# First attention of a two-block kernel rebuilt on 64-row score tiles

### Which function is being tuned?

```python
proj = h @ w_in          # q, k, v of every branch, forget logits, 4096 gate columns
# stick-breaking (batch 0)
log_keep = where(strict, log_sigmoid(-z), 0); log_between = reverse_cumsum(log_keep) - log_keep
a = where(strict, exp(log_sigmoid(z) + log_between), 0);  y0 = a @ v
# dilated: three groups with their own windows and slopes (batches 1 to 3)
s = q @ k.T / 8 - slope * dist (masked);  lse = logsumexp(s);  p = exp(s - lse)
y1 = sum_g softmax_g(lse)[g] * (p_g @ v_g)
# forgetting (batch 4)
s = q @ k.T / 8 + cum[q] - cum[k];  y2 = softmax(masked s) @ v
# differential (batches 5 and 6: two components of 32 columns)
w = p[:, 0] - lam * p[:, 1];  y3 = rms_norm(w @ v) * (1 - lambda_init)
x = x + sum_n(sigmoid(gate_n) * (y_n @ w_branch[n])) @ w_out
```

### What does the change do?

Queries and keys keep two heads in the 128 partitions, and each score product reads 64 rows of them; the order alternates between the two halves. The sign of query and bias is turned, so one instruction adds the bias and takes the minimum per row. Probabilities of batches 1 to 4 are scaled by VectorE before they are turned. Values of batches 0 to 4 are the stationary operand, 64 columns wide, and give the output with channels on partitions; the three dilated groups add up in one PSUM bank. There are four score tiles, a rotation of four work banks, and a new order on all engines. The forget sums go through DRAM into a bias tile in place of two more rows of the query and key tiles. Only the differential branch is still turned at the end.

```diff
             def scores(b):
-                wait(pe, scores_out, b)
-                if b:
-                    wait(pe, pt_ready, 3 * b if b < 6 else 3 * 6)
...
-                for h in range(4):
-                    for t in range(TT):
-                        w = P * (t + 1)
...
-                        last = mm(out, q[:, h, toks], k[:, h, 0:w], start=True, stop=True)
+                banks = [att_bank(pe, "S", b, j) for j in range(3)]
+                q, k = q_n[:, b % 2], k_n[:, p % 2]
+                def part(h, t, s):
+                    rows = slice(HD * h, HD * h + HD)
...
+                    return mm(out, q[rows, s, t * P:(t + 1) * P], k[rows, s, 0:P * (t + 1)], start=True, stop=True)
...
             def pv(b):
+                if b < 5:
+                    for j, t, kt in ((0, 0, 0), (1, 1, 0), (2, 1, 1)):
+                        for h in range(4):
+                            out = y[HD * (h % 2):HD * (h % 2) + HD, (h // 2) * SEQ + t * P:(h // 2) * SEQ + (t + 1) * P]
+                            last = nc.tensor.matmul(out, v_n[:, p % 4, kt, h * HD:(h + 1) * HD], pt_n[:, j, h * P:(h + 1) * P],
+                                                    start=(b in (0, 1, 4) and j == 0 and h < 2), stop=False,
+                                                    skip_group_check=True)
...
             def scores_in(b):            # VectorE
+                for t, h in NSA_ROWS:
...
+                    v.tensor_tensor_reduce(s[:, lo:lo + w], src, add, 1.0, 3.0e38, ALU.add, ALU.min,
+                                           accum_out=negmax[:, b, 4 * t + h:4 * t + h + 1]).then_inc(probs_max, 1)
...
             def sticks_between():        # VectorE: scans of batch 0, then
+                k_out(1)
+                v.tensor_tensor(s_0[:], s_0[:], t, ALU.subtract).then_inc(sb_e, 1)
...
             # order on TensorE
-            for p in range(6):
-                product_t(q of p); few_rows if p == 0; product_t(k of p)
-                if p > 1: turn(p - 1)
-                product_n(v of p)
-                if p == 1: turn(0)
-                if p: pv(p - 1)
-                scores(p)
+            for p in range(4):
+                q_part(p, 0, 1)
+                if p == 2:
+                    pv(0)
+                k_part(p, 0, 1)
+                v_part(p, 0)
+                scores(p)
+                v_part(p, 1)
+                if p == 0:
+                    pe.wait_ge(wf_ready, 2)
+                    few_rows(wfh, wfl, 4, 4).then_inc(f_done, 1)
+                if p == 1:
+                    turn(0)
+            q_part(4, 0, 1); k_part(4, 0, 1); turn(1); v_part(4, 0); scores(4); pv(1); v_part(4, 1); turn(2)
+            q_part(5, 0); pv(2); q_part(5, 1); turn(3); k_part(5, 0); pv(3); k_part(5, 1); turn(4)
+            v_part(5, 0); scores(5); pv(4); v_part(5, 1)
+            # gates 0 to 3, in halves, with scores(6), turn(5), pv(5), turn(6), pv(6) between them
...
-            turn_ys(ys1, ys_turned, ys_ready)      # 16 transposes, 8 + 8 high and low parts
+            # 4 transposes of ysd, one high and one low part; those of batches 0 to 4 were taken straight from their banks
```

More of the change, by code:

```diff
@@ L129, with attention_work_banks @@
 NSA_WORK = nsa_work_banks()
+ATT_STEPS = (("S", 0), ("S", 1), ("T", 0), ("S", 2), ("S", 3), ("T", 1), ("S", 4), ("T", 2), ("T", 3), ("T", 4),
+             ("S", 5), ("S", 6), ("T", 5), ("T", 6), ("Y", 0))
+ATT_SLOT = (0, 1, 2, 3, 0, 1, 2)
+ATT_Y = (4, 5, 5, 5, 4, 5, 4)
+def attention_work_banks():
+    uses, freed = {}, [("norm_lo", KT)] * 4
+    n = 0
+    for stage, b in ATT_STEPS:
+        uses[stage, b] = []
+        for j in range(1 if stage == "Y" else 3):
+            uses[stage, b].append((n % 4,) + freed[n % 4])
+            freed[n % 4] = ("probs_max", 8 * b + (4, 6, 8)[j]) if stage == "S" else ("pt_ready", 3 * b + j + 1)
+            n += 1
+    return uses
+ATT_WORK = attention_work_banks()
 PAD = 136
@@ L344, in branch_bank, with att_bank, att_banks @@
                     (aux[:, 4, :], aux[:, 5, :], acc[0][:, :], acc[1][:, :])[m % 4])
+        def att_bank(engine, stage, b, j=0):
+            bank, what, count = ATT_WORK[stage, b][j]
+            engine.wait_ge({"norm_lo": norm_lo, "probs_max": probs_max, "pt_ready": pt_ready}[what], count)
+            return aux[:, bank, :]
+        def att_banks(stage, b):
+            return [aux[:, bank, :] for bank, what, count in ATT_WORK[stage, b]]
         def nsa_bank(engine, stage, b, j=0):
@@ L661, in _ @@
             load(io["strip"], stripsb[:], strip_io)
+            pool.wait_ge(probs_max, 8)
+            load(bias_b[:, 0], io["bias1"][2], bias_in[0])
+            pool.wait_ge(probs_max, 16)
+            load(bias_b[:, 1], io["bias1"][3], bias_in[1])
             pool.wait_ge(cum_out, 1)
[L664 to L669, removed]
+            load(io["cums"], cum[:, 0, :], cum_io)
+            pool.wait_ge(cum_io, 16)
+            pool.wait_ge(probs_turned, 3)
+            load(s_0[:, 0:4 * SEQ], io["cums"].rearrange("(a h) n -> a (h n)", a=1).broadcast_to([P, 4 * SEQ]), cum_in)
+            pool.wait_ge(probs_max, 24)
+            load(bias_b[:, 0], io["bias1"][4], bias_in[0])
+            pool.wait_ge(scores_done, 4)
+            g.memset(q_n[:, 1], 0.0).then_inc(q_zero, 1)
+            pool.wait_ge(probs_max, 32)
+            load(bias_b[:, 1], io["bias1"][5], bias_in[1])
+            pool.wait_ge(scores_done, 5)
+            g.memset(q_n[:, 0], 0.0).then_inc(q_zero, 1)
             pool.wait_ge(ro_sq, 1)
@@ L827, in q_out @@
                 act.wait_ge(mm_done, 3 * p + 1)
-                wait(act, scores_done, p - 1)
                 bank = acc[g % 2]
                 if p < 5:
[L831 to L844, removed]
+                    wait(act, scores_done, p - 1)
+                    a.activation(q_n[:, p % 2].rearrange("p s n -> p (s n)"), bank[:], ACT.Copy,
+                                 scale=-(HD ** -0.5) if p else HD ** -0.5).then_inc(acc_out[g % 2], 1)
+                    return
+                act.wait_ge(q_zero, 2)
+                for comp in range(2):
+                    for h in range(2):
+                        rows = slice(HD * h + 32 * comp, HD * h + 32 * comp + 32)
+                        ins = a.activation(q_n[rows, (p + comp) % 2].rearrange("p s n -> p (s n)"), bank[rows, :], ACT.Copy,
+                                           scale=-(32 ** -0.5))
+                ins.then_inc(acc_out[g % 2], 1)
             def v_out(p):
@@ new lines, in v_out, with sticks_log @@
+                wait(act, pv_done, p - 3)
+                a.activation(v_n[:, p % 4].rearrange("p t n -> p (t n)"), acc[g % 2][:], ACT.Copy).then_inc(acc_out[g % 2], 1)
+            def sticks_log():
+                t = pt_n[:].rearrange("p a n -> p (a n)")
+                act.wait_ge(probs_max, 8)
+                a.activation(t, s_0[:], ACT.Abs).then_inc(sb_l, 1)
+                act.wait_ge(sb_l, 1)
+                a.activation(t, t, ACT.Exp, scale=-1.0).then_inc(sb_l, 1)
+                act.wait_ge(sb_l, 2)
+                a.activation(t, t, ACT.Ln, bias=1.0).then_inc(sb_l, 1)
@@ new lines, in sticks_exp @@
+            def sticks_exp():
+                act.wait_ge(sb_e, 1)
+                a.activation(s_0[:], s_0[:], ACT.Exp).then_inc(probs_ready, 1)
+            def exps(b):
+                s = s_n[ATT_SLOT[b]]
+                for n, (t, h) in enumerate(NSA_ROWS):
+                    act.wait_ge(probs_max, 8 * b + n + 1)
+                    w = P * (t + 1)
+                    lo = h * P if t == 0 else 512 + h * SEQ
+                    ins = a.activation(s[:, lo:lo + w], s[:, lo:lo + w], ACT.Exp, scale=-1.0,
+                                       bias=negmax[:, b, 4 * t + h:4 * t + h + 1],
+                                       accum_out=rowsum[:, b, 4 * t + h:4 * t + h + 1])
@@ L872, in exps, with ys_hi_out @@
                 ins.then_inc(probs_ready, 1)
             def pt_out(b):
+                banks = att_banks("T", b)
+                wait(act, pv_done, b)
                 for j in range(3):
                     act.wait_ge(probs_turned, 3 * b + j + 1)
-                    a.activation(pt_b1[:, j, :], aux[:, (3, 4, 0)[j], :], ACT.Copy).then_inc(pt_ready, 1)
+                    a.activation(pt_n[:, j, :], banks[j], ACT.Copy).then_inc(pt_ready, 1)
+            def ys_hi_out(n):
+                act.wait_ge(pv_done, (1, 4, 5)[n])
+                a.activation(ysh1[:, 2 * n:2 * n + 2, :].rearrange("p s n -> p (s n)"), aux[:, (4, 5, 4)[n], :], ACT.Copy
+                             ).then_inc(ys_hi, 1)
@@ L879, in _ @@
             for p in range(6):
                 split_hi(act, 3 * p + 3)
-                q_out(p)
-                split_hi(act, 3 * p + 4)
-                if p == 0:
[L884 to L890, removed]
+                if p == 5:
+                    pt_out(3)
+                    split_hi(act, 3 * p + 4)
+                    q_out(p)
+                    pt_out(4)
```

(270 more changed lines are left out.)

149 lines of the change are left out of this document (59 added, 90 removed).

### What does the profiler show before the change?

One profiled execution on the slowest core, in us unless ns is written; L12 is line 12 of the kernel. 1 busy time (PEld: TensorE's weight loads), 2 busy tenths in 40 slices (PEclk: granted clock), 3 DMA queues, 4 the chain that ended last, 5 costly groups with the idle time before them and its releaser, 6 DMA issues.

```text
span 1271.1 us, 19069 instructions
## 1 busy us (share of the span) xinstructions
PE 1211.5 (95%) x7404; PEld 1071.3 (84%) x7404; DVE 775.4 (61%) x967; ACT 600.4 (47%) x841; POOL 176.6 (14%) x178
## 2 busy tenths in 40 slices
PE   6999999998899999999999799999899987999997
PEld 5899999998788888888888688888699976888885
DVE  5645565448588644754455577764576866777742
ACT  6633664344344343544335444443476765544441
POOL 1000000005122200230110122220101101222200
PEclk9979999999899999999999899999899998999999
DMA  9244343544354555554454455555543225455530
GB/s 350 104 164 142 132 139 133 193 166 151 147 192 174 200 211 199 186 187 144 155 199 166 149 181 183 198 177 191 188 147 135 99 100 199 166 181 184 196 133 34
DMA packets 32006, 212.04 MB, mean 167 GB/s; under 512 B 4198, under 2 KB 4862, under 8 KB 7625
## 3 DMA queue, kind: packets, MB, share of 16 engines
q1 hardware_dynamic: 28936, 201.68, 44.2%
q0 software_dynamic: 2720, 9.26, 2.2%
q10 hardware_dynamic: 288, 0.23, 0.1%
HBM read 210.08 MB, written 1.07 MB: 166 GB/s over the span
## 4 chain that ended last, share of the span: by engine, by line
PE 82%; issue 6%; DVE 4%; ACT 4%; POOL 2%; DMA 1%; SPq 0%; DVEq 0%; POOLq 0%; ACTq 0%
PE acc L396 38%; PE acc L483 18%; PE aux L396 10%; PE acc L485 9%; POOL gate L683 1%; PE acc L436 1%; PE acc L440 1%; PE acc L438 1%; DMA raw<-in_stream 1%; ACT wh L369 1%; PE aux L2133 1%; PE aux L2194 1%; PE aux L545 1%; DVE x L1577 1%; ACT ns L1107 1%
## 5 line engine op out<-in xcount | busy, mean ns | idle before, releaser
L369 ACT ACTIVATE wh<-raw 128x2048 fp32r<-128x2048 f32 x190 | 364.1, 1918 | 275.2 <-PE acc L396 121.6
L377 DVE TENSOR_TENSOR wl<-raw,wh 128x2048 fp32r<-128x2048 f32 x126 | 288.1, 2293 | 258.2 <-ACT wh L369 250.3
L483 PE MATMUL acc<-hx,wh 128*128 128x512 f32 x960 | 339.9, 399 | 0.8 <-DVE hx L1455 0.8
L485 PE MATMUL acc<-hx,wl 128*128 128x256 f32 x960 | 270.4, 282 | 0.0
L396 PE MATMUL acc<-hx,wh 128*128 128x256 f32 x1280 | 236.4, 287 | 2.1 <-DVE hx L560 2.1
L483 PEld LDWEIGHTS acc<-hx,wh 128*128 128x128 f32 x960 | 181.4, 189 | 45.5 <-issue 1.9
L396 PEld LDWEIGHTS acc<-hx,wh 128*128 128x128 f32 x1280 | 202.4, 194 | 5.4 <-DVE wl L377 2.4
L384 DVE TENSOR_TENSOR wl<-raw,wh 128x1024 fp32r<-128x1024 f32 x128 | 164.4, 1285 | 37.0 <-ACT wh L369 36.9
L485 PEld LDWEIGHTS acc<-hx,wl 128*128 128x128 f32 x960 | 182.7, 190 | 0.0
L396 PE MATMUL acc<-hx,wl 128*128 128x256 f32 x640 | 182.5, 285 | 0.0
L396 PEld LDWEIGHTS acc<-hx,wl 128*128 128x128 f32 x640 | 124.3, 194 | 0.0
(11 more groups left out here) (351 smaller groups left out, 1887.8 us busy)
## 6 DMA issues: line engine op xcount, KB each, us to landing
raw<-in_stream SPq DMA_DIRECT2D x190, 1024.0 KB, 4.8
bias_b<-in_bias POOLq DMA_DIRECT2D x7, 512.0 KB, 3.7
grow<-in_grows POOLq DMA_DIRECT2D x4, 512.0 KB, 3.9
nbias<-strip POOLq DMA_DIRECT2D x4, 512.0 KB, 4.2
x<-in_x SPq DMA_DIRECT2D x2, 512.0 KB, 4.2
y<-x SPq DMA_DIRECT2D x1, 1024.0 KB, 3.9
decay<-in_decay POOLq DMA_DIRECT2D x1, 512.0 KB, 3.9
growb<-in_grows POOLq DMA_DIRECT2D x1, 512.0 KB, 5.7
```

Source lines behind the costliest of these rows:

```text
L369: nc.scalar.activation(wh[:, s, :], raw[:, s, :], ACT.Copy).then_inc(hi_ready, 1)
L377: nc.vector.tensor_tensor(wl[:, s, :], raw[:, s, :], wh[:, s, :].bitcast(F32), ALU.subtract).then_inc(lo_ready, 1)
L483: nc.tensor.matmul(out[:, :], wh[:, s, cols], hx[:, k].rearrange("p a n -> p (a n)"), start=(k == 0), stop=False, skip_group_check=True)
L485: last = nc.tensor.matmul(out[:, 0:SEQ], wl[:, s, cols], hh[:, k, :], start=False, stop=(k == KT - 1), skip_group_check=True)
```

### What were the times without the change?

| | before |
|---|---|
| median of 3 runs | 1273.7 us (1271.94 to 1274.66) |
| profiled execution, its own time | 1273.08 us |
| span in the trace | 1271.1 us |
| TensorE busy | 1211.5 us (95%) |
| VectorE busy | 775.4 us (61%) |
| ScalarE busy | 600.4 us (47%) |
| mean granted TensorE clock | 0.978 |
| DMA read | 210.08 MB, 166 GB/s over the span |

### What did the forecast say?

TensorE was taken to bound this stage, with the attention work between projections in full on the chain of waits. Gains summed to 29.5 us, less 1.5 us net for new waits: 1245.5 us predicted, range 1238 to 1255.

### Did it help?

New time over old: 0.9744, so faster.

The changed kernel takes 1241.93 us (median of 4 runs, 1241.73 to 1242.41) against 1273.86 us before: a ratio of 0.9744 with a 95% interval of 0.9724 to 0.9764, which is 31.9 us. The profiled executions have spans of 1239.8 and 1271.1 us, 31.3 us apart. In a second set of runs the changed kernel gave a ratio of 0.9721 (0.9678 to 0.9765).

A forecast was written before the change was run, and what follows sets the result against it.

The forecast's parts named there:

- second wait for the copy of turned probabilities: TensorE's other wait for ScalarE's copy of turned probabilities, 1.0 us, was to go in the same way as the first.
- forget product between query and key: This product stops TensorE for 1.7 us between query and key; some 1.3 us was to come back.
- end: transposes, high and low parts: At the stage's end, 12 of 16 transposes and three quarters of high and low parts done earlier: about 3 us.
- Shorter work: Scores and values take the second attention's forms: 12.4 us from five batches, 2.6 us from the two differential batches' scores.
- Gap and low clock: A projection between turning and first values product removes wait and clock drop: 2.4 + 4.6 + 2.2 = 9.2 us.
- Smaller gains: Forget product between query and key, 1.3 us, and earlier transposes and high and low parts at the end, about 3 us.
- New waits: Second batch's key copy behind VectorE's scans and two batches of exponentials in a row on ScalarE: 1.5 us net lost.
- case for slower: Longer hand-overs stall TensorE at most batches, clock drops at four or five, 9 us each: near 1285 us; slower 0.03.

### Why was the prediction right?

1245.5 us was forecast, in a range of 1238 to 1255, and 1241.9 us was measured. The main cause of the gain is that TensorE, which sets the pace of this stage, has 15 us less attention work there, and that the gaps between this work, with the low clock behind one of them, are closed: about another 14 us.

| term | forecast | from the two traces |
|---|---|---|
| shorter scores and values, at full clock | 15.0 us | 15.1 us |
| first values product: wait 2.4, low clock 4.6 + 2.2 | 9.2 us | 9.0 us |
| second wait for the copy of turned probabilities | 1.0 us | 1.0 us |
| waits for the exponentials (1.6) and a query copy (0.4) | none | 2.0 us |
| forget product between query and key | 1.3 us | 1.7 us |
| first projection, start and first products | none | about 1 us |
| end: transposes, high and low parts | 3 us | 1.7 us |
| new waits | -1.5 us | 0 |
| together | 28.0 us | 31.5 us |

The two large terms were right in size and in kind. The forecast fell 3.5 us short, mostly through waits that it left out (2.0 us) and waits that it feared (1.5 us). Two roundings in it change nothing: the scores of the two differential batches, half of 2.48 us each, are 2.5 us and not 2.6 us, and 28.0 us off 1273.7 us is 1245.7 us and not 1245.5 us.

**Shorter work: right.** The step took the times of the new forms from the second attention of the kernel before, 1.51 us for the scores of a batch and 1.45 us for its values. Seven scores and seven values took 42.8 us of the chain before (2.83 + 10.03 + 5.44 + 5.44 + 5.30 + 5.45 + 5.44 + 2.86), 4.6 us of it through the low clock; they take 7 x 1.51 + 5 x 1.46 + 2 x 2.63 = 23.1 us after. Two runs show why: with the products of the two array halves issued half by half and not in turn, scores take 2.27 us a batch in the one and values 2.39 us in the other, and the stage, from the first scores to the last gate projection, grows by 5.4 and 4.65 us. So 10 of the 15 us come from the alternating order, in which products run in two halves of the array at the same time: the records of the values begin two and two, 0.007 us apart, a pair every 0.109 us. The other 5 us were not isolated. Part of them is the same overlap, as it is not quite gone half by half: the two halves still meet in the middle of a batch. 24 records of the values, one every 0.109 us, would take 2.62 us, an estimate from this spacing, and the old form took 2.63 us; so for the values the swap of operands without the overlap would give next to nothing. The Trainium skill, "TensorEngine Tiling (Array Packing)", section "Key Properties", says that different tiles of the array can load weights and multiply in parallel; the traces agree, with 1.51 us against 2.27 us for the same products.

**Gap and low clock: right, and shown.** The step said that TensorE's wait of 2.4 us for ScalarE's copy of the turned probabilities brought the slow stretch, and that a projection in between would remove both. With the first values product put back behind its turning, TensorE idled 3.94 us, the granted clock then stood at 0.50 (1.2 GHz), the product took 2.83 us and the stage 6.3 us more. With small products filling most of that gap the clock stayed at 1.00, the product took 1.53 us and the stage 4.0 us more. With the half-by-half orders added to the first of these edits, TensorE idled 2.60 us, about as long as before the change, and the clock fell to 0.50 as well. So the low clock followed the idle time, not the kind of work. The Trainium skill, "TensorE: Matmul & The Clock Gate", Part 1, says that the clock is set by how busy the array has been lately; these runs agree, with 0.50 behind 3.94 us of idle time and 1.00 behind 1.20 us. The term came to 9.0 us: 2.4 us of wait, 4.6 us in the pair of values and scores, and 2.0 us in the projection behind it, which took 13.67 us where the one behind the next pair took 11.71 us (chain of waits, kernel before):

```profile
73.13 13.67 PE acc L396 x96
...
99.31 11.71 PE acc L396 x96
```

**Smaller gains: mis-sized.** The forget product, which made TensorE wait 1.7 us between query and key, was to give 1.3 us. It gave all of the 1.7 us, since the low part of the key weights was ready at 19.4 us, well before the query projection ended. The end of the gates, where the finished branches are transposed and split, gave 1.7 us and not 3: transposes fell from 1.91 to 0.60 us and the high parts from eight copies to one, but ScalarE's split of the next weight chunk (1.81 us) and VectorE's low part of it (1.23 us) stand on the chain as they did before. Two waits of TensorE were left out of the forecast and went too, for the exponentials and for a query copy (kernel before; us in total, times, longest us):

```profile
PE aux L1863 <- ACT s_b L869: 1.6, 1, 1.6
...
PE acc L436 <- ACT q_b L832: 0.4, 1, 0.4
```

About 1 us came at the start, where the first chunk's split began at 9.07 us and not 9.80 us. Nothing shows that this belongs to the change: in the other traces of the changed kernel and its edits the split began anywhere from 8.79 to 9.74 us. This 1 us is put down to luck.

**New waits: the step that failed.** 1.5 us were set aside for a key copy that now stands behind the stick-breaking scans on VectorE and for two batches of exponentials in a row on ScalarE, and no wait came. The key copy of the second batch does stand behind the scans, as feared, but ends at 50.70 us, while TensorE is still at half a value projection; the scores that need it begin at 51.41 us. The forecast's case for slower, waits at the longer hand-overs with a drop of the clock behind each, needed just such waits; TensorE is busy without a break from 20 to 260 us. What of that is owed to the four score tiles and four work banks and what to the new order was not tried apart.

### What carries over to other kernels?

When TensorE sets the pace, price small products by the same form elsewhere in the same trace, and issue those of two array halves in turn: half by half the same products took 1.5 to 1.6 times as long. Look at what follows an idle gap of TensorE, not only at its length: the 2.4 us wait before stood for 9.0 us, and a projection moved into it took all of that away. Where whole times scatter by more than an edit is worth, measure the edit between two anchors inside the trace.

### What did the hardware show that was not expected?

The low clock behind a gap did not last longer behind a longer gap. It stood from 63.9 to 77.6 us behind a wait of 2.4 us in the kernel before, from 60.2 to 67.1 us around the end of an idle time of 3.94 us with the values product put back, and from 61.7 to 65.1 us with 2.60 us of idle time when the half-by-half orders were added. Behind idle times of 1.20 us (the filled gap) and 1.6 us (wait for the exponentials before) it stayed at 1.00.

Rows of 1.00 can mislead at the start of a trace. Ahead of the first projection after the change TensorE idled 1.5 us, and the rows from 14 us on show 1.00; but its records begin 0.21 us apart until 16.5 us and 0.12 us apart from then on, and with the same kernel run again, behind 2.1 us of idle time, the row from 15 to 17 us shows 0.50. The low clock seems not to be on record that early in the first of the two traces. So this gap had slow work behind it and the 1.6 us above had not; the length of the gap alone does not tell, and what else decides was not looked into.

The time behind the last gate projection varied from 985 to 995 us between runs whose code is the same there, while the rebuilt stage repeated to 0.01 us in two traces. What varies behind the gates was not looked into.
